# Attention probabilities transposed by DMAs on one queue, wider rows for the samples' values, and a new order of weight loads

**Profile.** The page is one execution under the profiler, slowest core; times in us unless marked ns, Lnnn a source line. Parts: engine busy times, 40 slices in busy tenths (PEclk is TensorE's granted clock), DMA queues, the critical chain, the costliest instruction groups (busy, mean ns, idle before and its releaser), DMA issues.

```text
span 904.2 us, 15945 instructions; the slowest of 8 cores (893.6 to 904.2 us)
## 1 busy us (share of the span) xinstructions
PE 825.4 (91%) x5196; PEld 452.5 (50%) x5196; DVE 513.0 (57%) x1126; ACT 324.7 (36%) x556; POOL 212.5 (23%) x303
## 2 busy tenths in 40 slices
PE   4697999978789998999989999999999998999994
PEld 2253656535454444445545555455555554555552
DVE  2755654583947995732223587796778873324212
ACT  2356564656637744311122411323122411341111
POOL 3187353635487000240001011110111111000000
PEclk9999999989999999999999999999999999999998
DMA  8997652526146800789994287663744595001001
GB/s 164 283 196 146 137 165 78 178 40 144 22 73 88 146 1 1 160 186 190 171 158 71 42 205 114 92 86 96 146 67 65 77 219 74 2 1 76 1 1 73
DMA packets 34369, 95.74 MB, mean 106 GB/s; under 512 B 4304, under 2 KB 9936, under 8 KB 32336
## 3 DMA queue, kind: packets, MB, share of 16 engines
q0 software_dynamic: 22608, 52.05, 38.7%
q1 hardware_dynamic: 10672, 36.23, 12.0%
q10 hardware_dynamic: 1008, 6.44, 2.1%
HBM read 121.84 MB, written 17.23 MB: 154 GB/s over the span
## 4 chain that ended last, share of the span: by engine, by line
PE 73%; DVE 8%; DMA 7%; ACT 5%; issue 5%; another core or an unknown queue 0%; SPq 0%; DVEq 0%; ACTq 0%; POOL 0%; POOLq 0%
PE ps L595 48%; PE ps L751 14%; PE ps L638 5%; DMA arena<-x 3%; PE ps L650 3%; DMA arena<-ck 2%; DMA arena<-w_o 2%; DVE arena L1019 2%; PE ps L680 2%; ACT arena L856 1%; DVE arena L1303 1%; DVE arena L1043 1%; DMA arena<-arena 1%; DVE arena L1186 1%; ACT arena L979 1%
## 5 line engine op out<-in xcount | busy, mean ns | idle before, releaser
L595 PE MATMUL ps<-arena 128*128 128x416 bf16 (+3 forms) x2802 | 516.7, 344 | 24.9 <-DVE arena L1045 14.2
L595 PEld LDWEIGHTS ps<-arena 128*128 128x128 bf16 x2802 | 270.1, 98 | 261.2 <-issue 38.8
L751 PE MATMUL ps<-arena 128*128 128x416 bf16 (+1 forms) x880 | 160.6, 342 | 7.6 <-DMA arena<-w_down 4.3
L1001 ACT ACTIVATE arena<-ps 128x416 f32<-128x416 f32 (+1 forms) x110 | 56.6, 515 | 243.7 <-PE ps L595 139.0
L1303 DVE SCALAR_TENSOR_TENSOR arena<-arena 128x128 f32<-128x128 bf16 (+1 forms) x376 | 121.3, 391 | 24.2 <-DMA arena<-ck 13.3
L1258 DVE TENSOR_TENSOR arena<-ps,arena 128x416 bf16<-128x416 f32 (+1 forms) x110 | 64.5, 586 | 123.6 <-PE ps L595 104.7
L751 PEld LDWEIGHTS ps<-arena 128*128 128x128 bf16 x880 | 86.2, 99 | 76.7 <-issue 12.1
L638 PE MATMUL ps<-arena 128*128 128x416 bf16 (+1 forms) x480 | 96.1, 359 | 25.5 <-DVE arena L1052 15.4
L1019 DVE SCALAR_TENSOR_TENSOR arena<-arena 128x416 bf16<-128x416 f32 (+9 forms) x160 | 93.0, 643 | 19.1 <-ACT arena L814 15.2
L638 PEld LDWEIGHTS ps<-arena 128*128 128x128 bf16 x480 | 48.7, 103 | 70.9 <-issue 39.8
L1008 ACT ACTIVATE arena<-arena 128x416 bf16<-128x416 f32 (+1 forms) x40 | 20.9, 544 | 137.0 <-DVE arena L1265 92.1
(11 more groups left out here) (109 smaller groups left out, 523.8 us busy)
## 6 DMA issues: line engine op xcount, KB each, us to landing
arena<-w_gu POOLq DMA_DIRECT2D x44, 256.0 KB, 14.4
arena<-arena SPq DMA_DIRECT2D x40, 223.0 KB, 7.7
arena<-ck POOLq DMA_DIRECT2D x32, 256.0 KB, 4.8
arena<-cv POOLq DMA_DIRECT2D x32, 256.0 KB, 4.4
y<-arena SPq DMA_DIRECT2D x8, 832.0 KB, 4.7
arena<-w_down POOLq DMA_DIRECT2D x2, 2048.0 KB, 61.6
arena<-x ACTq DMA_DIRECT2D x2, 1664.0 KB, 9.3
x<-arena SPq DMA_DIRECT2D x2, 1664.0 KB, 6.5
```

The costliest lines, as they stand in the source:

```text
L595: ins = e.matmul(out=out, lhsT=l, rhs=r, start=(n == 0), stop=(n == len(pairs) - 1))
L751: ins = e.matmul(out=b[:, 0:n], lhsT=dn[j][:, 128 * d:128 * d + 128], rhs=inter[:, j, 0:n], start=(j == 0), stop=(j == NJ - 1))
L1001: e.activation(out=sgv[:, 0:n], in_=psf(key)[:, 0:n], func=AF.Silu).then_inc(*ac.up(("free",) + key, ("sg", f, j)))
```

**Old kernel.**

| what | value |
|---|---|
| median of 3 runs | 909.41 us (906.97 to 910.21) |
| profiled execution, its own time | 905.86 us |
| its span (slowest core) | 904.2 us |
| TensorE (PE) busy | 825.4 us, 91% |
| VectorE (DVE) busy | 513.0 us, 57% |
| ScalarE (ACT) busy | 324.7 us, 36% |
| GpSimd (POOL) busy | 212.5 us, 23% |
| PE, 290 to 390 us (attention) | 93.35 of 100 us busy, DMA share 0.47 |
| PE, 390 to 480 us (first feed-forward tile) | 85.66 of 90 us busy, DMA share 0.93 |
| PE, 880 to 904 us (end) | 11.75 of 24 us busy |

**Computes.**

```python
def cross_attn(h, k, v, w_q, w_o):
    q = (h @ w_q).reshape(B, L, MEM_HEADS, MEM_HEAD_DIM)          # 4 heads of 256
    s = jnp.einsum('blhd,bmhd->bhlm', q, k).astype(jnp.float32) / math.sqrt(MEM_HEAD_DIM)
    p = jax.nn.softmax(s, axis=-1).astype(v.dtype)
    o = jnp.einsum('bhlm,bmhd->blhd', p, v).reshape(B, L, D_MODEL)
    return o @ w_o

def layer(x, ...):
    h = rmsnorm(x, g_mix); u = h @ w_in
    ...                                                            # pooling and convolution
    x = x + jnp.concatenate([ya, yb], axis=-1) @ w_out
    x = x + cross_attn(rmsnorm(x, g_attn), mk, mv, w_q, w_o)
    h = rmsnorm(x, g_ffn)
    x = x + (jax.nn.silu(h @ w_gate) * (h @ w_up)) @ w_down        # 1024 -> 2816 -> 1024
    return x, ...
...
y = rmsnorm(x, g_final)
```

**Modification.** TensorE no longer transposes the probabilities through PSUM, and ScalarE no longer copies them out. SyncE issues one transposing DMA for each block, SBUF to SBUF, at the place in the list of steps where "tr" stood. The samples' values come in rows of 256 (heads in pairs of half the memory) and not in rows of 128; a product with a selecting matrix joins the halves. The samples' steps are spaced in another way through the feed-forward tiles. The second norm's steps for the first group move among the products of the mixer's output. The loads of the feed-forward weights stand in another order on GpSimd's queue. The last output tile is stored in five pieces from two queues, in place of two pieces from one.

```diff
                 if t == 4 and j == 1:
                     yield "lnsum", 4
-                if t == 4 and j == 2:
+                    yield "tree", "n2", 1
+                if t == 4 and j == 3:
                     yield "ln", 4
-                if t == 4 and j == 6:
-                    yield "tree", "n2", 1
+                if t == 4 and j in (0, 5, 6, 7):
+                    yield "h2", 0, (0, 5, 6, 7).index(j)
...
-    out += [(("s_v", i, hh), 1.2) for i in range(32) for hh in range(2)]
+    out += [(("s_v", i), 1.7) for i in range(32)]
     out += [(("s_o",), 2.0), (("s_gap",), 3.0), (("s_oT",), 1.0), (("s_gap",), 3.0)]
-    return out + [(("s_w", i), 0.5) for i in range(8)] + [(("s_xs",), 0.5)]
+    return out + [(("s_w", i), 2.2) for i in range(8)] + [(("s_xs",), 0.0)]
...
-                yield from samples(1.75)
+                yield from samples(0.0 if j < 2 or j > 19 else 0.85 if 4 <= j < 8 else 2.25)
...
-                yield from samples(1.2 if f == 0 else 2.6)
+                yield from samples(1.2 if f == 0 else 0.0 if d < 2 else 3.2)
...
     yield "rs", "fin", 4
-    for i in range(4):
-        yield "y", 4, i
+    for i in range(5):
+        yield "ylast", i
...
-                elif what == "tr":
-                    u = st[1]
-                    e.wait_ge(*dv.at(("Pb", u)))
-                    b = bank(("tr", u)).bitcast(BF16)
-                    for m in range(8):
-                        ins = e.transpose(out=b[:, 128 * m:128 * m + 128], in_=Pb[u % 3][:, 128 * m:128 * m + 128], identity=idb)
-                    ins.then_inc(*mm.up(("tr", u)))
...
-                        e.wait_ge(*ac.at(("PT", 4 * tt + 3)))
+                        for i in range(4):
+                            e.wait_ge(*d_tr[i].at(4 * tt + i))
...
-                elif what == "tr":
-                    u = st[1]
-                    tt, i = divmod(u, 4)
-                    key = ("tr", u)
-                    e.wait_ge(*mm.at(key))
-                    if tt >= 2 and i == 0:
-                        e.wait_ge(*mm.at(("pv", tt - 2, 7)))
-                    e.activation(out=PT[tt % 2][:, :, 128 * i:128 * i + 128],
-                                 in_=psf(key).bitcast(BF16).rearrange("p (m t) -> p m t", m=8),
-                                 func=AF.Copy).then_inc(*ac.up(("free",) + key, ("PT", u)))
...
+                        if f == 4:
+                            use(EXP)
...
+                elif what == "ylast" and st[1] in (1, 3):
+                    lo, hi = YLAST[st[1]]
+                    e.wait_ge(*dv.at(("yl", hi - 1)))
+                    e.dma_start(out=xtile(y_d, FO[4], lo, hi), in_=xf(4)[:, lo:hi, :]).then_inc(*s_yl[0].up(lo))
...
                     if u >= 3:
-                        e.wait_ge(*mm.at(("tr", u - 3)))
+                        e.wait_ge(*d_tr[(u - 3) % 4].at(u - 3))
...
-                    r = s_slot[st[0:2]]
-                    key = what == "s_k"
-                    rows, w = (4, 256) if key else (8, 128)
-                    factor, acc = (sql, sacc) if key else (sp_, soa)
+                    r = s_slot[st]
+                    factor = sql if what == "s_k" else sph
...
-                    for i in range(rows) if key else range(4 * st[2], 4 * st[2] + 4):
-                        n = rows * st[1] + i
-                        row, by = sring[r % 3][:, w * i:w * i + w], factor[:, n:n + 1]
-                        done = [(what, n)] + ([("free",) + st[0:2]] if i == rows - 1 else [])
+                    for i in range(4):
+                        n = 4 * st[1] + i
+                        row, by = sring[r % 3][:, 256 * i:256 * i + 256], factor[:, n:n + 1]
+                        done = [(what, n)] + ([("free",) + st] if i == 3 else [])
...
+            e.wait_ge(*mm.at(("sc", 11, 1)))
+            load_gu(20, 23)
             e.wait_ge(*s_x2[1].at(0))
-            load_gu(20, 26)
-            e.wait_ge(*mm.at(("sc", 11, 1)))
-            load_gu(26, 29)
+            load_gu(23, 29)
+            e.wait_ge(*mm.at(("sc", 15, 1)))
+            load_gu(29, 33)
+            e.wait_ge(*dv.at(("Pb", 15)))
+            load_gu(33, 37)
+            e.wait_ge(*d_tr[3].at(15))
+            load_dn(0)
             e.wait_ge(*s_x2[2].at(0))
-            load_gu(29, 36)
-            e.wait_ge(*mm.at(("sc", 15, 1)))
-            load_gu(36, 40)
-            e.wait_ge(*dv.at(("Pb", 15)))
-            load_gu(40, 44)
-            for q in range(4):
-                e.wait_ge(*(mm.at(("tr", 15)), mm.at(("pv", 3, 7)), mm.at(("pv", 3, 7)), s_x2[4].at(0))[q])
-                load(d_dn[q], 0, dn_z[q], dn_d[:, dn_lo[q]:dn_lo[q] + dn_n[q]])
+            load_gu(37, 44)
+            e.wait_ge(*mm.at(("pv", 3, 7)))
+            load_dn(1)
+            load_dn(2)
+            e.wait_ge(*s_x2[4].at(0))
+            load_dn(3)
...
+                elif what == "tr":
+                    u = st[1]
+                    tt, i = divmod(u, 4)
+                    e.wait_ge(*dv.at(("Pb", u)))
+                    if tt >= 2 and i == 0:
+                        e.wait_ge(*mm.at(("pv", tt - 2, 7)))
+                    e.dma_start(out=PT[tt % 2][:, :, 128 * i:128 * i + 128], in_=Pb[u % 3], transpose=True).then_inc(*d_tr[i].up(u))
...
-        m["cv"] = f(f(cache_mem_v[0, sl]).reshape(NS, 256, 8, 128).transpose(0, 2, 1, 3)).reshape(128, -1)
+        m["cv"] = f(f(cache_mem_v[0, sl]).reshape(NS, 2, 128, 4, 256).transpose(0, 3, 1, 2, 4)).reshape(128, -1)
```

More of the change, by code:

```diff
@@ L45 @@
 FO = (0, 3, 1, 2, 4)
+YLAST = ((0, 2), (2, 4), (4, 6), (6, 7), (7, 8))
 class Sig:
@@ L129, in mixer_steps @@
                 yield "lnsum", t - 1
-            if c == 1 and t == 4:
+            if c == 2 and t == 4:
                 yield "sum", "n2", 0
@@ L157, in mixer_steps @@
                 yield "sq", "n1", 2, 1
-            if c == 1 and t > 1:
+            if t > 1 and c == (2 if t == 4 else 1):
                 yield "ln", t - 1
@@ L180, in mixer_steps @@
             yield "conv", 4
-            for k in range(8):
-                yield "h2", 0, k
         if t > 0:
@@ L250, in mixer_steps @@
         yield "h2", 1, j
+        if j < 4:
+            yield "h2", 0, 4 + j
 def attn_steps():
@@ L303, in attn_steps @@
         if u == 12:
-            yield from norm_steps(("n3", 0))
-        if u in (13, 14):
+            yield "tree", "n3", 0
+        if u == 13:
+            yield "sum", "n3", 0
+            yield "rs", "n3", 0
+        if u in (14, 15):
             for k in range(4):
-                yield "h3", 0, 4 * (u - 13) + k
+                yield "h3", 0, 4 * (u - 14) + k
     for j in range(8):
@@ L356, in ffn_steps @@
             if 1 <= f < 4:
-                yield from samples(1.75)
+                yield from samples(0.0 if j < 2 or j > 19 else 0.85 if 4 <= j < 8 else 2.25)
         if f == 3:
-            yield from samples(1000.0)
             yield "sq", "n3", 4, 0
@@ L363, in ffn_steps @@
             yield "dn", f, d
-            if f < 4 and d == 0:
+            if f == 3 and d < 2:
+                yield from samples((4.4, 1000.0)[d])
+            late = 1 if f == 3 else 0
+            if f < 4 and d == late:
                 yield "tree", "n3", f + 1
-            if f < 4 and d == 2:
+            if f < 4 and d == late + 2:
                 yield "sum", "n3", f + 1
@@ L452, in build_once @@
         d_xf = [sig("ld_xf%d" % i, 16) for i in range(2)]
+        d_tr = [sig("ld_transposed%d" % i, 16) for i in range(4)]
         d_sm = [sig("ld_sample%d" % i, 16) for i in range(3)]
@@ L456, in build_once @@
         s_kv = [sig("st_kv%d" % i, 16) for i in range(4)]
+        s_yl = [sig("st_ylast%d" % i, 16) for i in range(2)]
         s_old = sig("st_old_state", 16)
@@ L517, in build_once @@
         sq2 = at(183536, 8192, BF16, "p (k t) -> p k t", k=8)
-        rs2 = [at(o, 2048, F32) for o in (209768, 209768, 198384, 198384)]
+        rs2 = [at(o, 2048, F32) for o in (209768, 198504, 198384, 198384)]
         sst = [at(201712 + 64 * i, 64, F32) for i in range(3)]
@@ L534, in build_once @@
         sss = at(191216, 16, F32)
-        sob = at(191280, 256, BF16)
         sacc = [at(57856 + 1024 * i, 1024, F32) for i in range(4)]
         shi, slo = at(58880, 512, BF16), at(59392, 512, BF16)
-        soa = [at(57856 + 512 * i, 512, F32) for i in range(4)]
+        sph = at(190192, 512, F32)
+        shalf = at(191584, 8, F32)
+        sob = at(58880, 512, BF16)
+        ssel = at(191296, 128, BF16)
         sp_ = at(59904, 1024, F32)
@@ L542, in build_once @@
         gu_at = ([125952 + 2048 * i for i in range(3)] + [148480, 150528] + [132096 + 2048 * i for i in range(8)] + [152576, 154624]
-                 + [202416 + 2048 * i for i in range(5)] + [29184 + 2048 * i for i in range(6)] + [86912 + 2048 * i for i in range(3)]
-                 + [41472 + 2048 * i for i in range(7)] + [156672 + 2048 * i for i in range(4)] + [164864 + 2048 * i for i in range(4)])
```

(72 more changed lines are left out.)

**Outcome.** Run time went up by 3.3%.

The kernel took 939.09 us (937.55 to 942.05, 4 runs) against 909.21 us before: a ratio of 1.033, with a 95% interval of 1.029 to 1.037. It is slower by about 30 us; the slowest core's span went from 904.2 to 936.1 us. So runs are compared by their ratios.

What follows compares the result with a forecast made beforehand. TensorE was taken to bound the kernel where the change acts, so work leaving its queue counts in full. 909.4 - 24 of gains + 13 for block 15 + 1.5 for contention = 900 us, 8 chances in 10 for 887 to 917.

Steps and rivals of the forecast that it cites:

- the other blocks have over 7 us of slack: Attention, blocks other than 15: their transposing DMAs were taken to have over 7 us to land before TensorE needs them.
- 1.5 us allowed for contention: Attention: 1.5 us of loss allowed because the other blocks' 4 MB of transpositions compete with the weight loads.
- The wait for block 15: Last group's products start some 13 us late: transposition queued behind the residual store, 6.5 plus 7.7 us, about 5.5 not overlapped.
- The spacing of the samples' steps: Samples' last weights: wider spacing was to end TensorE's 3.4 us wait for w_o.
- VectorE's row work as off the path: VectorE's shorter row work was taken to be off the path; no gain or loss counted.
- TensorE's busy time fell by 10.4 us: Attention: 16 blocks' transpositions, each holding TensorE's queue 0.65 us, were to go, a gain of 10.4 us.
- the wait of 1.4 us for ScalarE's copy: Ahead of the last group's products in the attention: this wait was to go, a gain of 1.4 us.
- 4.3 us for w_down: TensorE's wait for the w_down weights: loads queued as room comes free were to end it, gaining 4.3 us.
- 3.4 us for w_o: TensorE's wait for w_o: wider spacing of the samples' last weights was to end it, gaining 3.4 us.
- the mixer's end: Second norm's steps, reordered among the mixer's output products: a possible gain of 2 us.
- the end of the kernel: Last output: a table load off the chain and a last stored piece a quarter of 832 KB, a gain of 2.5 us.
- The way named for the other side: Transposing DMAs beside weight loads take say 9 us against a block's 7: about 920 us; slower by over 0.5% given 0.21.

**Why the prediction was wrong.**

The prediction was 900 us with a range of 887 to 917, and 0.65 for a gain; the kernel took 939.09 us, 3.3% slower than before.

**The main cause.** The 16 transposing DMAs run on the same DMA engines as the loads of the feed-forward weights, and a backlog of loads stretches one from 3.0 us to between 18 and 28 us. That gives TensorE two waits, 20.3 and 20.4 us on the slowest core and 17 to 21 us on all eight. With only the transposition put back on TensorE the kernel took 906.2 us, a ratio of 1.001 to the kernel before where the change has 1.033: 3.2%, some 29 us.

**The step that failed first: "the other blocks have over 7 us of slack", with 1.5 us allowed for contention.** Both halves were wrong. The first blocks have no products of an earlier group between them, so they follow each other in 3.5 to 4 us, not 7, and the three buffers of probabilities cover little more than 10 us. And the price of a transposition was taken as one number, from plain copies of 223 KB at 7.7 us, where the question was what 20 loads of 256 KB queued at the same moment do to it. Those loads stand in the trace of before as well, at the start of the attention, with a DMA share of 1.04 from 284 to 300 us. The 1.5 us were 20.3 us. With the loads held until block 7 this wait was gone; it came back behind the held loads, where it reached 13.9 us.

**The wait for block 15: right place, too small, and mostly for another reason.** A wait of about 13 us was forecast, from the store of 1664 KB ahead in the queue and a transposition of 7.7 us. It was 20.4 us. With the transposition moved ahead of the store it was still 16.6 us, because the DMA itself took 18.2 us beside 14 loads, and the kernel's ratio stayed at 1.033. With the loads held as well it was 1.4 us, and with the loads held and the store in front 8.0 us. So the store alone makes 6.6 us, and with it the wait is 8 us and not 13; the loads are the larger part. The store and the transposition were priced too high, and the loads in front of this block at nothing.

**The spacing of the samples' steps, forecast as a gain of 3.4 us, was a loss.** The waits for the samples' last weights did go. But the new spacing gives VectorE up to 3.2 of sample work behind each down product (eight of them end a feed-forward tile), where a piece of keys counts 1.7: nearly two pieces for each 3.9 us of TensorE, while three buffers deliver one about every 2.4 us. So VectorE ends tile 1 about 10 us behind TensorE. Two waits of 8.3 us for its tree of squares follow, where there were 3.2 us. With the old spacing alone put back the ratio was 1.018, where the change has 1.033: 14 us. The prediction counted VectorE's row work as off the path, and it did not ask what the steps at the end of a tile, where TensorE needs VectorE, have to wait for.

**What came as forecast.** TensorE's busy time fell by 10.4 us (825.4 to 815.0), the wait of 1.4 us for ScalarE's copy went, and so did 4.3 us for w_down and 3.4 us for w_o. From 225 to 265 us TensorE is busy for 34.90 us, from 31.65: 3.3 us for the mixer's end, where 2 were forecast. From the end of TensorE's last down product to the end of the kernel it is 11.2 us (924.9 to 936.1), from 12.9 (891.3 to 904.2): 1.7 us, where 2.5 were forecast. That makes 24.5 us, and 24 us were forecast. The match of 10.4 us is closer than its working: the transpositions were busy for 9.8 us, and the rest is the net of small differences elsewhere.

**The sum.** 20.3 + 20.4 for the waits in the attention, 16.5 - 3.2 for those behind VectorE, 2.5 for a new wait of the product that joins the samples' halves, less 24.5, is 32.0 us; the spans differ by 31.9 us (936.1 and 904.2, the slowest core of each), the medians by 29.9. Terms of about 1 us are left out of it (the waits ahead of the down products for VectorE's last products of gate and up are 4.5 us, from 3.3), so that it closes to 0.1 us is chance.

**What the gains were worth.** With the transposition on TensorE and the old spacing, the rest of the change was 2.2% faster than the kernel before: 891.1 us against 910.0 us beside it, 19 us. The prediction had about 9 us for these parts (4.3 for w_down, 2 for the norm, 2.5 for the end). In the two traces the first transposition starts at 275.7 us, from 282.6 us, so 6.9 us are gained before the attention; no run separates the parts.

**The way named for the other side** was near: a transposing DMA slower beside the loads than a block lasts. It was given 9 us for each, evenly, and 920 us (with the forecast's own 24 us of gains and 13 us for block 15, 16 times 2 us would have come to about 930 us). In fact eleven of the sixteen land within 10 us, most of them in about 3, and five take 18 to 28 us, four of these where TensorE soon waits for them. The granted clock of 0.60 in the first 5 us after the first wait costs about 2 us more, an estimate.

**What to carry to other kernels.**

Work that moves from a busy engine to a DMA is priced by what the DMA queues hold at that moment, at its worst place, and not by a median of the kernel: list the transfers that are issued just before it, and compare its time to landing with the slack in buffers at that place. Move short transfers that somebody waits for away from bursts of loads, or keep the bursts small; but the loads have to run somewhere, and holding them back moved the collision here and brought waits for weights.

Background work for an engine that is idle on average can still stop the bottleneck, if it is placed where the bottleneck needs that engine within a few us and its own data come slower than the schedule assumes.

**What the runs showed of the hardware.**

A transposing DMA of 128 x 1024 bf16 from SBUF to SBUF takes 3.0 us from issue to landing alone. The plain copies of 223 KB in this kernel have a median of 7.7 us, whatever runs beside them. The transposing DMA moves in 1056 packets of about 256 bytes (3168 for three), where the packets of GpSimd's queue, which carries the weight loads, average 2.3 KB (52.05 MB in 22608).

Beside a backlog of those loads the same transfer takes up to 28 us (in the kernel of the change the five longest take 18.2 to 27.9 us), and SyncE is held up to 12.2 us in issuing one, from 1.2 us alone, so that what it issues behind it is late too. That many small packets would each wait behind a larger one of the loads fits these numbers: 66 packets on each of 16 engines, 2.3 KB at the 189 GB/s of that stretch shared by 16, or 0.19 us each, make about 13 us, an estimate. No run changed the size of the packets, so this stays a reading. The Trainium skill, "DMA: Bandwidth & Descriptors", section "Queues, rings and completion order", says that a DMA engine takes turns between the queues it has work for, a packet at a time. By that rule a queue of small packets gets the smaller share, and the trace agrees in kind: 3.0 us alone, 27.9 us beside the loads.
